# In the first two mixers' attention, the late turn of a finished branch moves from the end of its slot to the middle

## The edit

In each of the six slots with a late turn, TensorE makes the four transposes right behind the scores, ahead of the turn of the probabilities and the weighing; ScalarE copies the high part ahead of the exponentials; VectorE writes the low part ahead of the copy of the probabilities and the division. Instructions, sizes, buffers and semaphores are the same.

```diff
@@ tensor: for i in range(NS + WEIGH) @@
                         scores(i - SCORES)
                     if i < NS:
                         turn(i, 1)
+                    if i in LATE:
+                        late_turn(i)
                     if PROBS <= i < NS + PROBS:
                         turn_probs(i - PROBS)
                     if i >= WEIGH:
                         weigh(i - WEIGH)
-                    if i in LATE:
-                        late_turn(i)
@@ scalar @@
                     if i < NS:
                         turn_copy(i)
+                    if i in LATE:
+                        late_out(i)
                     if EXPS <= i < NS + EXPS:
                         exps(i - EXPS)
...
-                    if i in LATE:
-                        late_out(i)
```

## The program it belongs to

```python
for l in range(DEPTH):                      # DEPTH = 2
    ...
    u = modulate(x, sh_mix, sc_mix)
    (qa, ka, va, cq, ckv, krope, qc, kc, vc, qd, kd, vd) = jnp.split(u @ w_in[l], IN_SPLITS, axis=-1)
    o_a = swa_attention(...)                # 8 heads, windowed, with a sink
    o_b = mla_attention(...)                # 8 heads, 96 wide
    o_c = diff_attention(...)               # 4 heads, softmax(q1 k1) - lambda softmax(q2 k2), then rms_norm
    o_d = neighborhood_attention(...)       # 8 heads
    branches = (o_a, o_b, o_c, o_d)
    for n in range(N_BRANCH):
        merged = merged + jax.nn.sigmoid(u @ w_gate[l, n]) * (branches[n] @ w_branch[l, n])
    y = merged @ w_out[l]
    x = layer_norm(DN_ALPHA * x + g_mix[:, None, :] * y, ln1_g[l], ln1_b[l])
    ...                                     # experts; then two more blocks of other kinds
```

## Baseline

| | before |
|---|---|
| median of 3 runs | 3931.09 us (3929.53 to 3931.35) |
| profiled execution | 3933.04 us, span 3930.9 us |
| PE busy | 3474.8 us (88%) |
| VectorE (DVE) busy | 2612.3 us (66%) |
| ScalarE (ACT) busy | 1776.4 us (45%) |

### Profiler output for the unedited kernel

How to read it: one execution, slowest core, us unless ns; L and a number is a source line. 1 busy time by engine, 2 the same in 40 slices (tenths; PEclk the granted TensorE clock), 3 DMA queues, 4 the chain that set the end, 5 groups by cost and what they waited for, 6 DMA issues and landing times. The chain is left out here.

```text
span 3930.9 us, 63855 instructions
## 1 busy us (share of the span) xinstructions
PE 3474.8 (88%) x19858; PEld 3017.6 (77%) x19858; DVE 2612.3 (66%) x5129; ACT 1776.4 (45%) x3245; POOL 69.1 (2%) x62
## 2 busy tenths in 40 slices
PE   4888889799999996788898799999978899898798
PEld 3766767688888886676687688888867789687697
DVE  6664558967777776574569877777766466545565
ACT  2343412955555553243325755555533344344353
POOL 0010000000000000010000000000000200000000
PEclk9988989999999998888999999999989889999899
DMA  6614523067777766305332277777744054453242
GB/s 231 211 30 139 176 100 115 3 211 243 244 241 239 238 217 194 119 14 187 129 129 86 70 230 243 244 241 240 236 154 151 6 193 165 140 192 103 87 176 112
DMA packets 271481, 636.86 MB, mean 162 GB/s; under 512 B 38911, under 2 KB 90647, under 8 KB 265198
## 3 DMA queue, kind: packets, MB, share of 16 engines
q1 hardware_dynamic: 233122, 561.56, 42.7%
q10 hardware_dynamic: 38220, 73.55, 5.6%
HBM read 633.89 MB, written 1.15 MB: 162 GB/s over the span
## 5 line engine op out<-in xcount | busy, mean ns | idle before, releaser
L146 PE MATMUL experts_ps_h<-uP_lo,experts_u_hi 128*128 128x256 f32 x1728 | 489.2, 283 | 0.0
L147 PE MATMUL experts_ps_h<-uP_hi,experts_u_lo 128*128 128x256 f32 x1728 | 489.2, 283 | 0.0
L145 PE MATMUL experts_ps_h<-uP_hi,experts_u_hi 128*128 128x256 f32 x1728 | 488.2, 283 | 0.0
L137 ACT ACTIVATE experts_u_hi<-kept 128x512 fp32r<-128x512 f32 x432 | 269.0, 631 | 353.4 <-PE experts_ps_h L147 350.5
L140 DVE TENSOR_TENSOR experts_v_lo<-v_w,experts_v_hi 128x512 fp32r<-128x512 f32 x432 | 299.2, 692 | 161.8 <-ACT experts_v_hi L137 158.5
L140 DVE TENSOR_TENSOR experts_u_lo<-kept,experts_u_hi 128x512 fp32r<-128x512 f32 x432 | 291.5, 689 | 154.1 <-ACT experts_u_hi L137 141.6
L137 ACT ACTIVATE experts_v_hi<-v_w 128x512 fp32r<-128x512 f32 x432 | 272.3, 630 | 201.5 <-PE expert_y L147 201.0
L145 PE MATMUL expert_y<-experts_v_hi,experts_w_hi 128*128 128x512 f32 x864 | 343.2, 397 | 1.1 <-DVE experts_w_lo L140 1.1
L146 PE MATMUL expert_y<-experts_v_lo,experts_w_hi 128*128 128x512 f32 x864 | 338.4, 392 | 0.0
L145 PEld LDWEIGHTS experts_ps_h<-uP_hi,experts_u_hi 128*128 128x128 f32 x1728 | 331.0, 192 | 8.4
L146 PEld LDWEIGHTS experts_ps_h<-uP_lo,experts_u_hi 128*128 128x128 f32 x1728 | 331.0, 192 | 8.4
(11 more groups left out here) (553 smaller groups left out, 8140.6 us busy)
## 6 DMA issues: line engine op xcount, KB each, us to landing
v_w<-in_peer_v SPq DMA_DIRECT2D x256, 512.0 KB, 4.2
kept<-in_peer_u SPq DMA_DIRECT2D x216, 512.0 KB, 4.3
kept<-in_ada_w_all ACTq DMA_DIRECT2D x140, 512.0 KB, 5.4
up_w<-in_ffn_w_up SPq DMA_DIRECT2D x44, 1024.0 KB, 5.7
od_in_w<-in_od_w_in SPq DMA_DIRECT2D x36, 1024.0 KB, 5.1
in_w<-in_w_in SPq DMA_DIRECT2D x48, 752.0 KB, 5.3
merge_w_w<-in_w_gate SPq DMA_DIRECT2D x32, 1024.0 KB, 5.1
down_w<-in_ffn_w_down SPq DMA_DIRECT2D x44, 512.0 KB, 3.5
```

Source lines behind the costliest of these rows:

```text
L137: return act.activation(self.hi[at], value, ACT.Copy)
L145: pe.matmul(out, left.hi[left_at], right.hi[right_at], start=start, stop=False, skip_group_check=skip)
L146: pe.matmul(out, left.hi[left_at], right.lo[right_at], start=False, stop=False, skip_group_check=skip)
L147: return pe.matmul(out, left.lo[left_at], right.hi[right_at], start=False, stop=stop, skip_group_check=skip)
```

## Timing with the edit

New time over old: 0.9967, so close to no change.

| | before | after |
|---|---|---|
| median | 3932.4 us (9 runs, 3929.5 to 3937.6) | 3919.72 us (9 runs, 3914.91 to 3926.43) |
| ratio | | 0.9967, 95% interval 0.9957 to 0.9977 |
| span of the profiled execution | 3930.9 us | 3916.6 us |

The kernel got 12.7 us (0.33%) faster. To see where, I cut each attention at four moments that every kernel here has: the first turn of q and k, the start of the scores in slot 9, in slot 13 and in slot 16, and the start of the final turn of nat. The lengths are differences of start times in TensorE's timeline. The first attention begins at 213.76 us of the span before and the second at 1657.44 us, not at 1679.

The account below looks back on a forecast made before the run. Where the change acts, VectorE was taken to set the pace, so the gain is its idle time: 4.6 + 4.0 (mla) + 2.2 + 1.2 (diff) = 12.0 us; 3931.1 - 12.0 = 3919.1 us, range 3914 to 3925 us.

Parts of the forecast that it names:

- The loop through VectorE's order: Late-turn slots: low part ends VectorE's slot, TensorE then VectorE wait; moved, it ends about 2.5 us sooner, returning idle time.
- The size of mla: Mla turns: all of VectorE's idle time comes back, 4.6 us in the first attention and 4.0 us in the second.
- Diff, 3.4 us expected: Diff turns: of VectorE's 3.3 and 1.9 us idle, about 2.2 and 1.2 come back, as TensorE waits for the norm.
- Swa, nothing expected: Swa turns, nothing turned afterwards: no gain; exponentials come a little later, copies a little sooner.
- The sum: Both attentions: 4.6 + 4.0 + 2.2 + 1.2 = 12.0 us, all on the path.
- The strongest way to a slower kernel, 3937 us: Both attentions: norm wait delays weighing 3 us, lower clock, late tail exponentials 2 us, mla gives 2 us each; slower 0.05.

## Review

### Why the prediction was right on the time, and where its sum was not

The main cause: the change takes the low part of mla's finished branch off the end of VectorE's slot. Before, TensorE waited for it with the next turn of q and k, and VectorE then waited for the next scores. With the mla turn alone moved, the kernel took 3919.73 us, as much as the full change (3919.72 us) and 12.9 us less than before (3932.66 us; by the interval 8.7 to 18.5 us).

Point by point:

- **The loop through VectorE's order: right.** It was forecast that the low part would end about 2.5 us sooner and that VectorE's idle time behind mla would come back. In slot 9 of the first attention the low part ended 2.66 us sooner. In the slots with the mla turns each attention got 5.42 and 4.14 us shorter, where 4.6 and 4.0 us had been read as VectorE's idle time. With TensorE and ScalarE in the new order and VectorE in the old, those slots took 24.66 and 22.84 us, as long as before (24.39 and 22.84). So the early transposes and high part pay nothing unless VectorE's low part moves with them. VectorE's low part reads what they write; moving it alone was not tried.
- **The size of mla: slightly low in the first attention.** The missing 0.8 us is about what the lower clock cost there: in the old order slot 10 took 8.20 us, and 7.33 us once added matmuls kept TensorE busy ahead of it. That's a side effect; over the whole kernel the added matmuls changed nothing that can be told (3933.22 against 3932.66 us), and slots 9 to 13 still took 24.11 us. In the second attention, at full clock before and after, they went from 22.84 to 18.70 us.
- **Diff, 3.4 us expected: this step missed.** I took two thirds of VectorE's idle time behind the diff turns (3.3 and 1.9 us) for the price of the order. Moving diff and swa on top of mla left the median as it was (3919.72 against 3919.73 us, with intervals of 4 to 5 us to either side), and moving diff alone gave 3.4 us by the medians with an interval that holds zero (ratio 0.9984 to 1.0002). In the profiles two small things cancel. At full clock, with added matmuls in both kernels, the new order made slots 13 to 16 shorter by 1.0 us (19.13 against 20.13 us), so even there the order gave 2.0 us in the two attentions and not 3.4. But in slot 14 TensorE is still at the lower clock (its scores took 2.09 us instead of 1.14), and the new order puts the late turn, the wait for diff's norm (0.94 us) and the probabilities ahead of the next turn of q and k: at the clock it really got, the stretch took 21.78 and 21.77 us, against 21.45 and 21.21 us with diff turned last. That is one profile of each; the whole-kernel times can't show half a microsecond.
- **The stretch from slot 13 to 16 did get shorter than before, by 1.5 and 0.5 us, but not through the diff move.** It shortened by 1.8 and 1.1 us with mla moved alone, and the granted clock over it was then 0.84 in both attentions, where it had been 0.78 and 0.77. In the old kernel's first attention TensorE was back at full clock in slot 14, waited 3.35 us for the low part there, and did the scores of slot 15 in 2.09 us instead of 1.14; with mla moved alone that wait was 1.86 us and the scores took 1.14 us. Why the clock falls behind one wait and not behind another is not shown by these runs: with diff moved alone, waits of 2.64 and 2.63 us in slot 13 were followed by 26.12 us for these slots in one attention (clock 0.56 over 19 us of it) and by 18.84 us at full clock in the other.
- **Swa, nothing expected: right.** The stretch from slot 16 on went from 13.49 to 13.36 us, and no cost of the later exponentials shows in it.
- **The sum.** The predicted 12.0 us had 8.6 for mla and 3.4 for diff. The attentions gave 12.55 us: 9.56 in the mla slots, 2.02 in the diff slots, which the clock explains better than the move, 0.27 at the tail and 0.70 ahead of slot 9, where nothing was changed. The kernel got 12.7 us faster, so what attention saved was on the path, as forecast. That the time came out within 1 us of the forecast is luck in part: mla was undersized, and a gain by clock stood in for diff.
- **The strongest way to a slower kernel, 3937 us: one part of three was real.** It had the wait for diff's norm at a low clock, late exponentials at the tail, and only 2 us from mla in each attention. The wait at a low clock did eat diff's gain. The tail cost nothing, and mla gave all it was counted for.

TensorE had two speeds here: the scores of one slot took 1.14 us at a granted clock of 1.00 (2.4 GHz) and 2.09 us in stretches of 0.56 (most of it at 1.2 GHz), after an idle stretch of 2.9 us in slot 13. The Trainium skill, page "TensorE: Matmul & The Clock Gate", section "Part 1: The HAM clock gate", gives 1.2 GHz for an idle TensorE and 2.4 GHz for a busy one; the runs with added matmuls agree (1.00 in slots 13 to 15 of both attentions).

### What to carry to other kernels

When an engine's last work in a pipeline slot frees a buffer that another engine needs first in the next slot, move that work ahead in the order of the engine that frees it, and move the producers with it. Moving the producers alone gained nothing in the mla slots and made the kernel 15.6 us slower: 7.2 us of that came at the tails, where an early instruction that waited held up all behind it on its engine, in part at a lower clock; 6.1 us came in the diff slots, at a low clock, and were not taken apart. Where TensorE's granted clock in a stretch is below 1.00, the length of that stretch in one profile is a poor measure of an order; compare the orders with the clock held by added matmuls, and see that these end before the wait that they fill.

### What the hardware showed that was not expected

The same instructions in the same order took 26.12 us in one attention and 18.84 us in the next of one execution; the granted clock (0.56 over 19 us of the first, 1.00 in the second) is the only difference found between them. And nine added 128x256 matmuls without use (2.42 us in slot 13, 1.99 us in slot 14) made a stretch of 21.8 us take 19.1 us.
